# The first weight tile's rounding and split move to GpSimd, between two groups of its small loads

## The chip, the cores and the metric

The kernel runs on one core of one Trainium2 chip. The time is that of the device in microseconds (us), the median of several executions of the whole program.

## The reference, cut to what matters

Two transformer blocks stand behind each other, over 256 tokens of width 1024, all in float32. The change touches only the very start: the first layer of the first block.

```
mem_n = rmsnorm(mem, mem_norm)                       # mem: 256 x 1024
h     = rmsnorm(x, mix_norm[0])                      # x: 256 x 1024
mem_k, mem_v = split(mem_n @ w_mem_kv[0])            # 4 heads of 64 each: two column tiles of 128 for k, two for v
p     = h @ a_in[0]                                  # 3*768 columns for the gated convolution, 256 for q_mem
y_mem = softmax(q_mem @ mem_k^T / 8) @ mem_v
x     = x + concat(y_main, y_mem) @ w_o[0]           # then the feed-forward, the second layer, the second block
```

Many small vectors are inputs too: the gains of all norms, the taps of the convolution, two rows of query and key gains (a_qk_norm_2, 2 x 64), four rows lambda, and 16 meta tokens that the second block puts ahead of x.

## The kernel before

Every large product is made from split operands. A float32 matrix w is rounded to a high part w_hi, and w_lo = w - w_hi; the same for the moving side. A product is then three matmuls for each of the 8 tiles of the 1024 rows: high by high, high by low, low by high. So each weight tile has to be rounded (w_hi, by ScalarE in most places) and subtracted (w_lo, by VectorE or GpSimd) before TensorE can use it.

Weights stream through two slots (raw0 and raw1, with w_hi and w_lo for each). What is in a slot is a chunk. The first two chunks, stage mem0, hold three tiles of 128x1024 each: for chunk c the k columns of a pair of heads (q = 0), the v columns (q = 1) and the columns of a_in for q_mem (q = 2). Their six loads have a semaphore each (first_in[c][q]) and are issued by SyncE in `mixer` (line 440), with half of mem, then x, put between them.

The engines run in parallel; each has its own list of instructions in the order in which it is written, and waits on semaphores. The first 25 us go so:

- SyncE loads half of mem, tile (0,0), the other half, x, tiles (0,1), (0,2), and the second chunk's.
- TensorE (from line 1953) turns 13 times the identity onto itself into an unused bank (`fill`), turns mem in two halves and, behind each half, fills 5 more times. Then come the first product (`first_memory_tile`, line 2087: the high halves first, in a written order), the turning of x and the statistics of mem (`x_turned`, `row_stats(0)`), the second product, the statistics of x (`row_stats(1)`), the third product and the turning of the other vectors (`other_inputs`, line 1996). `mixer_part` (line 2105) says for each product which semaphore it waits for, and whether it is made by `product` (three matmuls per tile in turn) or by `heads_first` (all matmuls with w_hi, then, behind a further wait, those with w_lo).
- ScalarE (from line 893) squares mem, writes the high parts of mem times its gain, rounds tile (0,0) in the middle of these, squares x, writes the high parts of x (`gained(1, d, ...)`), and takes the inverse roots. Two of its four copies of x wait until all eight low parts of x are there (`xg_ready`, line 928).
- VectorE (from line 1379) writes the low parts of mem (`prepare(0, d, ...)`), subtracts tile (0,0) in the middle of these, writes diagonal matrices of row sums with which TensorE spreads the statistics (`spread`, line 1390), subtracts tile (0,1), spreads the sums of x, and writes the 8 low parts of x (`prepare(1, d, ...)`). Two scalings, the copies of x and the subtraction of tile (1,0) follow.
- GpSimd (from line 591) makes the constants and issues 15 small loads (`other_vectors`). Then it rounds tiles (0,1) and (0,2), subtracts (0,2), and later (1,1) and (1,2).

The semaphores that the change touches: tile_head and tile_rest (tile (c,0) rounded, subtracted), second_head and second_rest (tile (c,1)), head_ready and rest_ready (tile (c,2), and whole chunks later), vec_in (small vectors landed).

SyncE loads the third chunk into slot 0 when tile_rest, second_rest[0] and rest_ready say that the first chunk is split (`free`, line 424).

Of the kernel before, what the change touches and what calls it, by code (L numbers as in the profile page):

```python
# [21 lines left out]
F32 = mybir.dt.float32  # L22
F32R = mybir.dt.float32r
ACT = mybir.ActivationFunctionType
ALU = mybir.AluOpType
# [4 lines left out]
KT = D // P  # L30
# [7 lines left out]
HD = 64  # L38
# [69 lines left out]
def two_blocks(nc, A, out):  # L108
# [9 lines left out]
    with ctx:  # L118
# [456 lines left out]
        def _(gp):  # L575
# [29 lines left out]

            def other_vectors():
                for w, r in ((A["ffn_norm"], G_FFN), (A["final_norm"], G_FINAL), (A["ln_ffn1_2"], G_FFN1), (A["ln_mix_2"], G_LNMIX),
                             (A["ln_ffn2_2"], G_FFN2), (A["conv_w"][0], G_CONV), (A["b_latent_norm_2"][0], G_LATENT), (A["b_q_norm_2"][0], G_BQ)):
                    src = rows_of(w)
                    gp.dma_start(vecs[r:r + src.shape[0], :], src).then_inc(vec_in, 16)  # L610
                gp.dma_start(vecs2[0:1, :], A["a_subln_2"]).then_inc(vec_in, 16)
                for r in range(2):
                    for half in range(2):
                        gp.dma_start(vecs2[1 + r:2 + r, half * HD:(half + 1) * HD], A["a_qk_norm_2"][0, r:r + 1, :]).then_inc(vec_in, 16)
                gp.dma_start(metain[:, :], A["meta_tokens_2"]).then_inc(meta_in, 16)
                gp.dma_start(lamb[:, :, :], bass.AP(A["a_lambda_2"].tensor, A["a_lambda_2"].offset, [[0, P], [HD, 4], [1, HD]])).then_inc(vec_in, 16)

            other_vectors()

# [46 lines left out]
            n = KT * P  # L666
            for q, signal in ((1, second_head), (2, head_ready)):
                gp.wait_ge(first_in[0][q], 16)
                gp.tensor_copy(w_hi[0][:, q * n:(q + 1) * n], raw[0][:, q * n:(q + 1) * n]).then_inc(signal, 1)
            split(0, 2 * n, 3 * n).then_inc(rest_ready, 1)  # L670
            gp.wait_ge(second_head, 2)
# [140 lines left out]
        def _(act):  # L812
# [99 lines left out]
            for d in range(KT):  # L912
                act.wait_ge(turned, d // 2 + 1)
                gained(0, d, input_tile(d))
                if d == KT // 2 - 1:
                    first_tile_head(0, 0, tile_head)
            memory_squares(1)
# [402 lines left out]
        def _(v):  # L1320
# [74 lines left out]

            for d in range(KT // 2):
                prepare(0, d, d % 2, input_tile(d))
            split_first_tile(0)
            for d in range(KT // 2, KT):
                prepare(0, d, d % 2, input_tile(d))  # L1400
            v.wait_ge(rows_summed, 4)
            settle(v.tensor_tensor(row_sums[:, 0, :], row_sums[:, 0, :], row_sums[:, 1, :], ALU.add))
            spread(0, row_sums[:, 0, :])
            second_tile_of = slice(KT * P, 2 * KT * P)
            v.wait_ge(second_head, 1)
            v.tensor_tensor(w_lo[0][:, second_tile_of], raw[0][:, second_tile_of], w_hi[0][:, second_tile_of].bitcast(F32),
                            ALU.subtract).then_inc(second_rest[0], 1)
            v.wait_ge(rows_summed, 6)
            spread(1, row_sum)
            for d in range(KT):  # L1410
                prepare(1, d, d % 2, input_tile(KT + d))
# [487 lines left out]
        def _(pe):  # L1899
# [67 lines left out]
            for half in range(2):  # L1967
                pe.wait_ge(mem_in[half], 16)
                for n in range(half * KT // 2, (half + 1) * KT // 2):
                    turn_inputs(n, memin)  # L1970
                if half == 0:
                    fill(2)
                    pe.wait_ge(vec_first, 48)
                    turn(bank[:, 7, 0:G_FIRST], vecs[0:G_FIRST, :], G_FIRST).then_inc(vecs_turned, 1)
                fill(5)

# [19 lines left out]
            def other_inputs():  # L1996
                pe.wait_ge(vec_in, 16 * 14)
                pe.wait_ge(x_copied, 2)
                turn(bank[:, 6, 0:P], vecs[:, :])
                turn(bank[:, 6, P:P + 3], vecs2[0:3, :], 3).then_inc(vecs_turned, 1)  # L2000
                pe.wait_ge(meta_in, 16)
                for d in range(KT):
                    ins = turn(bank[:, 5, d * META:(d + 1) * META], metain[:, d * P:(d + 1) * P], META)
                ins.then_inc(meta_turned, 1)
# [100 lines left out]
            def mixer_part(stage, u, p, moving, cols, before=None, tiles=range(KT)):  # L2105

                g, n = stage.first + u, mixer_order(stage, u)
                heads = g == 0 and p == 2 or g == 2 and p == 0
                if g == 0 and p == 0:
                    first_memory_tile(bank[:, 0, 0:width(cols)], *moving)  # L2110
                    return
                if p == 0 and (stage.name == "mem0" or stage.name == "diff" and u >= 2):
                    pe.wait_ge(tile_rest, first_tiles(stage, u))
                elif g < 2 and p == 1:
                    pe.wait_ge(second_rest[g], 1)
                elif g == 1:
                    pe.wait_ge(rest_ready, 2)
                elif heads:
                    pe.wait_ge(head_ready, g + 1)
                elif p < 2:  # L2120
                    pe.wait_ge(rest_ready, g + 1)
# [6 lines left out]
                if heads:  # L2128
                    ins = heads_first(*at, lambda: pe.wait_ge(rest_ready, g + 1))
                else:  # L2130
                    ins = product(*at, 0 in tiles, KT - 1 in tiles)
# [586 lines left out]
```

## Time and profile before

| | |
|---|---|
| median of three runs | 1662.08 us (1662.07 to 1662.51) |
| profiled execution, its own time | 1662.25 us |
| its span in the profile | 1660.5 us |
| TensorE busy (matmul) | 1651.1 us, 99% |
| VectorE, ScalarE, GpSimd busy | 994.3, 863.9 and 611.2 us |

The span runs from the first to the last recorded instruction. PE is TensorE's matmul and PEld its weight loading, which overlaps it; DVE is VectorE, ACT ScalarE, POOL GpSimd, SP SyncE. A row of a timeline gives the start, the duration, the engine, the line of the kernel, the operation, out<-in, the sizes, and a count where like instructions are merged. In brackets stands how long the engine was idle before it, and what ended that.

### The profile page before, as it was taken

Reading aid. Unit: us, or ns where it says so; the run is one execution under the profiler, and the core shown is the slowest. Engines: PE = TensorE matmul, PEld = TensorE weight load, DVE = VectorE, ACT = ScalarE, POOL = GpSimd, SP = SyncE. Lnnn points to the kernel's source line nnn. Section 1 sums busy time; section 2 is a strip of 40 time slices with the busy share of each in tenths; the row PEclk is TensorE's granted clock in tenths of the full one; section 3 lists DMA queues with packets and bytes.
Section 4 is the critical chain, followed back from the end, with each engine's and each line's share of the span. In section 5 each row is a group of like instructions: output and inputs, shape, how many; then the busy total and the mean of one; then the engine's idle time right before and its main releaser. Section 6 shows DMA issues by size and latency. Waiting matters only on the chain.

```text
span 1660.5 us, 34023 instructions
## 1 busy us (share of the span) xinstructions
PE 1651.1 (99%) x12906; PEld 1597.9 (96%) x12906; DVE 994.3 (60%) x1376; ACT 863.9 (52%) x1322; POOL 611.2 (37%) x494
## 2 busy tenths in 40 slices
PE   9999999999999999999999999999999999999999
PEld 8999998999999899999999999999999998899997
DVE  6785556656655656545567755455554559775544
ACT  7355454455554554443477654444445347765542
POOL 7124334354333543333332233333333525333320
PEclk9999999999999999999999999999999999999999
DMA  9568767553777756666544566666656632466673
GB/s 244 157 169 251 228 191 206 153 140 107 221 230 209 192 161 182 174 180 174 153 121 109 142 188 176 179 176 178 184 171 176 180 99 65 134 182 196 179 200 104
DMA packets 540288, 284.83 MB, mean 172 GB/s; under 512 B 12665, under 2 KB 534512, under 8 KB 540208
## 3 DMA queue, kind: packets, MB, share of 16 engines
q1 hardware_dynamic: 539296, 282.37, 61.3%
q0 software_dynamic: 848, 1.33, 0.4%
q8 instruction: 56, 0.92, 0.2%
q14 instruction: 24, 0.20, 0.0%
q10 hardware_dynamic: 64, 0.02, 0.0%
HBM read 281.29 MB, written 5.53 MB: 173 GB/s over the span
## 4 chain that ended last, share of the span: by engine, by line
PE 94%; DVE 3%; ACT 1%; DMA 1%; POOL 0%; issue 0%; SPq 0%; ACTq 0%; DVEq 0%
PE bank L1910 24%; PE bank L1912 24%; PE bank L1911 24%; PE bank L2620 7%; PE bank L2631 3%; PE bank L1926 1%; PE bank L1922 1%; PE bank L1923 1%; PE bank L1950 1%; DMA raw<-in_w_mem_kv 1%; PE bank L2227 0%; PE bank L2635 0%; DVE w_lo L1337 0%; PE bank L2452 0%; PE bank L2060 0%
## 5 line engine op out<-in xcount | busy, mean ns | idle before, releaser
L1910 PE MATMUL bank<-xg_hi,w_hi 128*128 128x256 f32 (+1 forms) x2504 | 717.9, 287 | 0.0
L1912 PE MATMUL bank<-xg_hi,w_lo 128*128 128x256 f32 (+1 forms) x2504 | 714.4, 285 | 0.0
L1911 PE MATMUL bank<-xg_lo,w_hi 128*128 128x256 f32 (+1 forms) x2504 | 712.6, 285 | 0.0
L1910 PEld LDWEIGHTS bank<-xg_hi,w_hi 128*128 128x128 f32 x2504 | 472.2, 189 | 2.1 <-POOL w_lo L588 0.4
L1912 PEld LDWEIGHTS bank<-xg_hi,w_lo 128*128 128x128 f32 x2504 | 472.4, 189 | 0.0
L1911 PEld LDWEIGHTS bank<-xg_lo,w_hi 128*128 128x128 f32 x2504 | 471.1, 188 | 0.5
L693 POOL TENSOR_TENSOR up<-gate,up 128x256 f32<-128x256 f32 (+1 forms) x132 | 185.3, 1404 | 391.7 <-ACT gate L1256 391.4
L1343 DVE TENSOR_TENSOR w_lo<-raw,w_hi 128x1024 fp32r<-128x1024 f32 x132 | 161.7, 1225 | 244.2 <-ACT w_hi L843 244.2
L834 ACT ACTIVATE w_hi<-raw 128x2816 fp32r<-128x2816 f32 (+3 forms) x74 | 172.7, 2334 | 191.3 <-PE bank L1912 102.4
L1337 DVE TENSOR_TENSOR w_lo<-raw,w_hi 128x2816 fp32r<-128x2816 f32 (+3 forms) x68 | 196.8, 2894 | 105.5 <-ACT w_hi L834 105.4
L846 ACT ACTIVATE w_hi<-raw 128x1024 fp32r<-128x1024 f32 x132 | 139.6, 1058 | 124.9 <-PE bank L1912 120.3
L630 POOL TENSOR_TENSOR ssq<-ssq,sq 128x272 f32<-128x272 f32 (+1 forms) x56 | 121.8, 2175 | 220.5 <-ACT sq L858 210.8
L2620 PE MATMUL bank<-act_both,w_hi 128*128 128x512 f32 x528 | 178.5, 395 | 0.0
L1349 DVE TENSOR_TENSOR w_lo<-raw,w_hi 128x1024 fp32r<-128x1024 f32 x131 | 160.2, 1223 | 22.8 <-ACT w_hi L846 22.6
L1258 ACT ACTIVATE act_both<-up 128x256 f32 (+3 forms) x132 | 56.0, 425 | 221.4 <-POOL up L693 221.4
L843 ACT ACTIVATE w_hi<-raw 128x1024 fp32r<-128x1024 f32 x132 | 138.8, 1052 | 18.1 <-PE bank L1912 12.9
L695 POOL TENSOR_TENSOR act_both<-up,act_both 128x256 f32 (+1 forms) x132 | 100.4, 760 | 103.6 <-ACT act_both L1258 103.6
L588 POOL TENSOR_TENSOR w_lo<-raw,w_hi 128x1024 fp32r<-128x1024 f32 (+3 forms) x28 | 84.7, 3036 | 136.2 <-ACT w_hi L834 58.2
L1910 PE MATMUL bank<-act_both,w_hi 128*128 128x272 f32 x462 | 133.1, 288 | 0.0
L1911 PE MATMUL bank<-act_both,w_hi 128*128 128x272 f32 x462 | 133.1, 288 | 0.0
L1912 PE MATMUL bank<-act_both,w_lo 128*128 128x272 f32 x462 | 132.6, 287 | 0.0
L2631 PE MATMUL bank<-act_both,w_lo 128*128 128x256 f32 x462 | 130.3, 282 | 0.0
(403 smaller groups left out, 2669.6 us busy)
## 6 DMA issues: line engine op xcount, KB each, us to landing
raw<-in_ffn_wi SPq DMA_DIRECT2D x176, 512.0 KB, 3.9
raw<-in_ffn_wo SPq DMA_DIRECT2D x32, 1408.0 KB, 7.1
raw<-in_w_gate SPq DMA_DIRECT2D x44, 512.0 KB, 3.9
raw<-in_w_up SPq DMA_DIRECT2D x44, 512.0 KB, 4.9
raw<-in_w_down SPq DMA_DIRECT2D x16, 1408.0 KB, 7.1
raw<-in_a_w_in SPq DMA_DIRECT2D x24, 512.0 KB, 5.3
raw<-in_a_in SPq DMA_DIRECT2D x20, 512.0 KB, 6.1
raw<-in_w_o SPq DMA_DIRECT2D x16, 512.0 KB, 4.7
```

Source lines behind the costliest of these rows:

```text
L693: gp.tensor_tensor(up, gate, up, ALU.mult).then_inc(act_full, 1)
L834: act.activation(w_hi[slot][:, 0:stage.size], raw[slot][:, 0:stage.size], ACT.Copy).then_inc(head_ready, 1)
L843: act.activation(w_hi[slot][:, GATE], raw[slot][:, GATE], ACT.Copy).then_inc(gate_head, 1)
L846: act.activation(w_hi[slot][:, UP], raw[slot][:, UP], ACT.Copy).then_inc(head_ready, 1)
L1337: v.tensor_tensor(w_lo[slot][:, 0:n], raw[slot][:, 0:n], w_hi[slot][:, 0:n].bitcast(F32), ALU.subtract).then_inc(rest_ready, 1)
L1343: v.tensor_tensor(w_lo[slot][:, GATE], raw[slot][:, GATE], w_hi[slot][:, GATE].bitcast(F32), ALU.subtract).then_inc(gate_rest, 1)
L1349: v.tensor_tensor(w_lo[slot][:, UP], raw[slot][:, UP], w_hi[slot][:, UP].bitcast(F32), ALU.subtract).then_inc(rest_ready, 1)
L1910: mm(to, lhsT=w_hi[slot][:, w], rhs=hi[:, k, cols], start=start and i == 0, stop=False)
L1911: mm(to, lhsT=w_hi[slot][:, w], rhs=lo[:, k, cols], start=False, stop=False)
L1912: ins = mm(to, lhsT=w_lo[slot][:, w], rhs=hi[:, k, cols], start=False, stop=stop and i == len(order) - 1)
L2620: mm(to.rearrange("p (a b) -> p a b", a=2), lhsT=w, rhs=f.both[:, :, k, f.act_cols], start=start, stop=False)
L2631: ins = mm(to[:, 0:n], lhsT=w_lo[slot][:, w], rhs=f.hi[:, k, f.act_cols], start=False, stop=k == FT - 1)
```

## The change

Five things change, all before the third product.

1. GpSimd rounds tile (0,0) and subtracts it, with the signals that ScalarE and VectorE gave before; those two lose their instructions for it.
2. GpSimd's small loads are in two groups: five norm vectors stay ahead of the first tile, and the rest is issued between the first tile's subtraction and the second tile's rounding. The two rows of a_qk_norm_2, each wanted twice, come in one transfer in place of four, so 12 loads are issued in place of 15, and the wait for them counts 11 in place of 14.
3. VectorE writes the first two low parts of x ahead of its subtraction of tile (0,1).
4. The second product (g == 0, p == 1) goes through `heads_first`: it starts at second_head and waits for second_rest ahead of its matmuls with w_lo.
5. The five fills behind the second half of mem go.

```diff
--- before.py
+++ after.py
@@ -603,19 +603,21 @@
             settle(gp.memset(vis[0:HD, KEYS_A + TOK - HD:LOGB], NEG))
             gp.sem_inc(consts, 1)
 
-            def other_vectors():
-                for w, r in ((A["ffn_norm"], G_FFN), (A["final_norm"], G_FINAL), (A["ln_ffn1_2"], G_FFN1), (A["ln_mix_2"], G_LNMIX),
-                             (A["ln_ffn2_2"], G_FFN2), (A["conv_w"][0], G_CONV), (A["b_latent_norm_2"][0], G_LATENT), (A["b_q_norm_2"][0], G_BQ)):
+            def norm_vectors(*named):
+                for w, r in named:
                     src = rows_of(w)
                     gp.dma_start(vecs[r:r + src.shape[0], :], src).then_inc(vec_in, 16)
+
+            def other_vectors():
+                norm_vectors((A["conv_w"][0], G_CONV), (A["b_latent_norm_2"][0], G_LATENT), (A["b_q_norm_2"][0], G_BQ))
                 gp.dma_start(vecs2[0:1, :], A["a_subln_2"]).then_inc(vec_in, 16)
-                for r in range(2):
-                    for half in range(2):
-                        gp.dma_start(vecs2[1 + r:2 + r, half * HD:(half + 1) * HD], A["a_qk_norm_2"][0, r:r + 1, :]).then_inc(vec_in, 16)
+                gp.dma_start(vecs2[1:3, :].rearrange("r (a n) -> r a n", n=HD),
+                             bass.AP(A["a_qk_norm_2"].tensor, A["a_qk_norm_2"].offset, [[HD, 2], [0, 2], [1, HD]])).then_inc(vec_in, 16)
                 gp.dma_start(metain[:, :], A["meta_tokens_2"]).then_inc(meta_in, 16)
                 gp.dma_start(lamb[:, :, :], bass.AP(A["a_lambda_2"].tensor, A["a_lambda_2"].offset, [[0, P], [HD, 4], [1, HD]])).then_inc(vec_in, 16)
 
-            other_vectors()
+            norm_vectors((A["ffn_norm"], G_FFN), (A["final_norm"], G_FINAL), (A["ln_ffn1_2"], G_FFN1), (A["ln_mix_2"], G_LNMIX),
+                         (A["ln_ffn2_2"], G_FFN2))
 
             def clear_ssq(e):
                 gp.wait_ge(stats_done, e)
@@ -664,9 +666,13 @@
                         gp.tensor_tensor(gated_ssq, gated_ssq, gated_sq[:, s, :], ALU.add).then_inc(ssq_ready, 1)
 
             n = KT * P
-            for q, signal in ((1, second_head), (2, head_ready)):
+            for q, signal in ((0, tile_head), (1, second_head), (2, head_ready)):
                 gp.wait_ge(first_in[0][q], 16)
                 gp.tensor_copy(w_hi[0][:, q * n:(q + 1) * n], raw[0][:, q * n:(q + 1) * n]).then_inc(signal, 1)
+                if q == 0:
+                    gp.wait_ge(tile_head, 1)
+                    gp.tensor_tensor(w_lo[0][:, 0:n], raw[0][:, 0:n], w_hi[0][:, 0:n].bitcast(F32), ALU.subtract).then_inc(tile_rest, 1)
+                    other_vectors()
             split(0, 2 * n, 3 * n).then_inc(rest_ready, 1)
             gp.wait_ge(second_head, 2)
             gp.tensor_tensor(w_lo[1][:, n:2 * n], raw[1][:, n:2 * n], w_hi[1][:, n:2 * n].bitcast(F32),
@@ -912,8 +918,6 @@
             for d in range(KT):
                 act.wait_ge(turned, d // 2 + 1)
                 gained(0, d, input_tile(d))
-                if d == KT // 2 - 1:
-                    first_tile_head(0, 0, tile_head)
             memory_squares(1)
             act.wait_ge(x_in, 16)
             act.wait_ge(rows_summed, 4)
@@ -1393,21 +1397,20 @@
                     ins = v.tensor_scalar(diag[:, e, t, :], ident[:, :], sums[:, t:t + 1], None, ALU.mult)
                 ins.then_inc(diag_ready, 1)
 
-            for d in range(KT // 2):
-                prepare(0, d, d % 2, input_tile(d))
-            split_first_tile(0)
-            for d in range(KT // 2, KT):
+            for d in range(KT):
                 prepare(0, d, d % 2, input_tile(d))
             v.wait_ge(rows_summed, 4)
             settle(v.tensor_tensor(row_sums[:, 0, :], row_sums[:, 0, :], row_sums[:, 1, :], ALU.add))
             spread(0, row_sums[:, 0, :])
             second_tile_of = slice(KT * P, 2 * KT * P)
+            for d in range(2):
+                prepare(1, d, d % 2, input_tile(KT + d))
             v.wait_ge(second_head, 1)
             v.tensor_tensor(w_lo[0][:, second_tile_of], raw[0][:, second_tile_of], w_hi[0][:, second_tile_of].bitcast(F32),
                             ALU.subtract).then_inc(second_rest[0], 1)
             v.wait_ge(rows_summed, 6)
             spread(1, row_sum)
-            for d in range(KT):
+            for d in range(2, KT):
                 prepare(1, d, d % 2, input_tile(KT + d))
             def copy_x():
 
@@ -1972,7 +1975,7 @@
                     fill(2)
                     pe.wait_ge(vec_first, 48)
                     turn(bank[:, 7, 0:G_FIRST], vecs[0:G_FIRST, :], G_FIRST).then_inc(vecs_turned, 1)
-                fill(5)
+                    fill(5)
 
             def row_stats(e):
 
@@ -1994,7 +1997,7 @@
                 row_stats(0)
 
             def other_inputs():
-                pe.wait_ge(vec_in, 16 * 14)
+                pe.wait_ge(vec_in, 16 * 11)
                 pe.wait_ge(x_copied, 2)
                 turn(bank[:, 6, 0:P], vecs[:, :])
                 turn(bank[:, 6, P:P + 3], vecs2[0:3, :], 3).then_inc(vecs_turned, 1)
@@ -2105,14 +2108,16 @@
             def mixer_part(stage, u, p, moving, cols, before=None, tiles=range(KT)):
 
                 g, n = stage.first + u, mixer_order(stage, u)
-                heads = g == 0 and p == 2 or g == 2 and p == 0
+                heads = g == 0 and p > 0 or g == 2 and p == 0
                 if g == 0 and p == 0:
                     first_memory_tile(bank[:, 0, 0:width(cols)], *moving)
                     return
                 if p == 0 and (stage.name == "mem0" or stage.name == "diff" and u >= 2):
                     pe.wait_ge(tile_rest, first_tiles(stage, u))
-                elif g < 2 and p == 1:
-                    pe.wait_ge(second_rest[g], 1)
+                elif g == 0 and p == 1:
+                    pe.wait_ge(second_head, 1)
+                elif g == 1 and p == 1:
+                    pe.wait_ge(second_rest[1], 1)
                 elif g == 1:
                     pe.wait_ge(rest_ready, 2)
                 elif heads:
@@ -2126,7 +2131,7 @@
                     pe.wait_ge(parts_read, 2 * n - 1 + p)
                 at = (bank[:, p, 0:width(cols)], g % 2, p * KT * P, moving, cols, tiles, before)
                 if heads:
-                    ins = heads_first(*at, lambda: pe.wait_ge(rest_ready, g + 1))
+                    ins = heads_first(*at, lambda: pe.wait_ge(second_rest[0], 1) if (g, p) == (0, 1) else pe.wait_ge(rest_ready, g + 1))
                 else:
                     ins = product(*at, 0 in tiles, KT - 1 in tiles)
                 if KT - 1 in tiles:
```

## Rows read from the trace of the kernel before

**Rows 1.** The page: busy time, and granted clock in the 40 slices.

```profile
PE 1651.1 (99%) x12906; PEld 1597.9 (96%) x12906; DVE 994.3 (60%) x1376; ACT 863.9 (52%) x1322; POOL 611.2 (37%) x494
...
PEclk9999999999999999999999999999999999999999
```

**Rows 2.** Chain that ended last, 10 to 23 us: start, duration, engine and line.

```profile
13.11 1.05 POOL w_hi L669
...
14.18 1.22 DVE w_lo L1406
15.41 1.18 DVE diag L1393 x2
16.58 3.14 DVE xg_lo L1360 x8
...
21.72 1.14 DVE w_lo L1387
...
22.91 0.38 PE bank L1910
```

**Rows 3.** Timelines of TensorE's weight loads and matmuls, 7 to 19 us.

```profile
8.52 0.86 PEld L1950 LDWEIGHTS bank<-ident,memin 128*128 128x128 f32 x8 [1.08 <-DMA memin<-in_mem]
...
9.45 0.71 PE L1950 MATMUL bank<-ident 128*128 128x128 f32 x5
...
14.66 0.61 PE L1983 MATMUL bank<-diag,ones 128*128 128x128 f32 x4
15.46 0.39 PE L1910 MATMUL bank<-mg_hi,w_hi 128*128 128x256 f32 x1 [0.19 <-DVE w_lo L1406]
...
18.42 0.61 PE L1983 MATMUL bank<-diag,ones 128*128 128x128 f32 x4
```

**Rows 4.** Timeline of GpSimd, 4 to 25 us.

```profile
4.01 0.68 POOL L610 DMA_DIRECT2D vecs<-in_ffn_norm  x1 [0.70 <-POOL vis L603]
...
8.68 1.94 POOL L614 DMA_DIRECT2D vecs<-in_a_qk_norm  x4
...
11.09 0.59 POOL L616 DMA_DIRECT2D lamb<-in_a_lambda  x1
...
15.19 1.13 POOL L669 CAST w_hi<-raw 128x1024 fp32r<-128x1024 f32 x1 [1.03 <-DMA raw<-in_a_in]
16.40 2.44 POOL L588 TENSOR_TENSOR w_lo<-raw,w_hi 128x1024 fp32r<-128x1024 f32 x1
22.34 2.75 POOL L672 TENSOR_TENSOR w_lo<-raw,w_hi 128x1024 fp32r<-128x1024 f32 x1 [3.50 <-ACT w_hi L902]
```

**Rows 5.** DMA issues from 1.3 to 1.35 us: what, queue, size, us to landing.

```profile
raw<-in_w_mem_kv SPq DMA_DIRECT2D x1, 512.0 KB, 5.9
```

**Rows 6.** Timeline of ScalarE, 8 to 18 us.

```profile
8.68 1.08 ACT L902 ACTIVATE w_hi<-raw 128x1024 fp32r<-128x1024 f32 x1
...
14.63 3.01 ACT L863 ACTIVATE xg_hi<-bank,gains 128x256 fp32r<-128x256 f32 x8
```

**Rows 7.** Timeline of VectorE, 12 to 17 us.

```profile
12.69 0.48 DVE L1393 TENSOR_SCALAR diag<-ident,row_sums 128x128 f32<-128x128 f32 x2
...
15.33 1.26 DVE L1393 TENSOR_SCALAR diag<-ident,row_sum 128x128 f32<-128x128 f32 x2
```

**Rows 8.** Timelines of GpSimd and VectorE, at 84 us and from 932 to 945.

```profile
83.92 4.66 POOL L588 TENSOR_TENSOR w_lo<-raw,w_hi 128x2048 fp32r<-128x2048 f32 x1 [36.79 <-ACT w_hi L834]
...
84.15 4.71 DVE L1500 TENSOR_TENSOR cy<-cy,qkv 128x256 f32<-128x256 f32 x1
...
932.84 2.28 DVE L1337 TENSOR_TENSOR w_lo<-raw,w_hi 128x2048 fp32r<-128x2048 f32 x1
935.04 3.81 DVE L1360 SCALAR_TENSOR_TENSOR xg_lo<-x,gains,xg_hi 128x272 fp32r<-128x272 f32 x4
...
944.28 0.90 DVE L1360 SCALAR_TENSOR_TENSOR xg_lo<-x,gains,xg_hi 128x272 fp32r<-128x272 f32 x2
...
933.25 5.30 POOL L630 TENSOR_TENSOR ssq<-ssq,sq 128x272 f32<-128x272 f32 x4 [17.05 <-ACT sq L858]
```

## The prediction, made before the changed kernel was run

> **What bounds the kernel now.** I read the page first: TensorE is busy for 1651.1 of 1660.5 us [rows 1]. It has next to no idle time to give back once the weights flow, so a change in the first stage counts by how much it moves the moment from which TensorE runs without stopping, and that shift is then carried to the end. So I went to the chain that ended last for the first 23 us [rows 2], and then to each engine's timeline around it.
>
> The chain there is not TensorE's. It goes from the landing of the second weight tile (13.1) to GpSimd's rounding of it, 1.05 us, to VectorE's subtraction that makes its low part (14.18, 1.22 us), to the two diagonal matrices of x's row sums (15.41, 1.18 us), to the eight low parts of x (16.58, 3.14 us, so 0.39 us each; they end at 19.72), and over two scalings and the copies of x to the low part of the next chunk's first tile (21.72 to 22.86). TensorE's next memory product waits for that at 22.91. From 19.72 to 22.91 everything hangs on the last low part of x: VectorE's copies follow it, ScalarE's copies of tiles 6 and 7 wait for it, and ScalarE's second inverse root stands behind those copies. So **the number to work out is the end of the eighth low part of x, now 19.72**.
>
> On TensorE itself the second product starts at 15.46 after an idle 0.19 us [rows 3]; its row statistics began at 14.66 and took 0.61, so it had been ready from about 15.2. That stall, some 0.2 us at the start of a product, is all that the reordering of the second product could win by itself.
>
> **Part by part.**
>
> *Five filling transposes of ident go.* They stand at 9.45, between the turning of the second half of mem and the first product, and at 0.11 us of weight loading each (0.86 for the eight at 8.52) took 0.54 us [rows 3]. TensorE gets to the first product, to x and to the row statistics some 0.5 us sooner, and is free at about 14.6. What it meets there is the second tile, below; so worth 0 at the end. They were also what kept TensorE working; the clock is dealt with under the rivals.
>
> *GpSimd does the first tile.* Five issues stay ahead of it. All 15 issues ran from 4.01 to 11.68 [rows 4], 0.51 us each, so five end at about 6.7. The first tile lands 5.9 us after its issue at 1.31 [rows 5], at 7.2. The rounding costs 1.04 (to 8.25), then the gap of 0.08 that stands between a rounding and a subtraction (15.19 + 1.13 to 16.40), then the subtraction, 2.44 [rows 4], to 10.75. TensorE wants the first tile's high part at 9.4 (there at 8.25) and its low part 12 matmuls later; at the pace of the second product, 24 from 15.46 to 18.42 [rows 3], that is 10.9 (there at 10.75): no stall, with 0.15 us to spare. ScalarE is rid of 1.08 us at 8.68 [rows 6] and VectorE of a subtraction as long as that of 14.18, 1.22 us [rows 2]; neither was on the chain there.
>
> *Seven issues behind it.* 15 become 12, and seven of these now stand between the subtraction and the second tile's rounding. The first behind a computing instruction costs 0.68 (the one at 4.01), six more 0.51: 3.7 us, from 10.75 to 14.5. The two gain rows as one transfer of four pieces are not in the trace: the least is one issue, 0.485 (a quarter of 1.94), the most four, 1.94. I take one, since the issue of lamb with its 128 rows costs 0.59, hardly more than one of a single row. The second tile lands at 13.1 as before, but GpSimd is busy issuing until 14.5. **The rounding ends at 15.5, not 14.16: 1.4 us later.** TensorE, now content with the high part, starts the second product at 15.6 against 15.46. What the heads-first order and the missing fills won is paid here.
>
> *Two low parts of x first.* ScalarE's high parts of x start at 14.63, 0.38 us each [rows 6]; the first two are there at 15.4, or up to 1.08 sooner. So VectorE has done two low parts between 15.1 and 16.2. That takes 0.79 us off what follows the diagonals: six are left, 2.36 us.
>
> *What now runs side by side.* This decides. Before, the third tile landed at 15.17, so VectorE's subtraction of the second tile (14.18) had GpSimd idle beside it [rows 2, 4]. Now the third tile has landed by the time that GpSimd ends the second rounding (15.5), so the third rounding follows without a gap, ahead of VectorE's subtraction, which needs a semaphore from it. In the trace these do not overlap freely. The diagonals at 15.33 took 1.26, those at 12.69 with GpSimd idle 0.48 [rows 7], and they ended 0.27 us after GpSimd's rounding did (16.32 and 16.59) [rows 4]. At 84.15 a product of two SBUF tensors on VectorE, 256 columns, took 4.71 us where 1024 columns take 1.22 [rows 2]: it started inside a GpSimd subtraction that began at 83.92 and took 4.66, and both ended together [rows 8]. The other way round, GpSimd's subtraction at 22.34 took 2.75, ending 2.24 after VectorE's subtraction (22.85) did [rows 2, 4]. The low parts of x read one operand from PSUM and are not held up: 0.39 each beside the GpSimd subtraction of 16.40.
>
> Who is next when both wait? At 932.84 VectorE subtracts until 935.12; GpSimd waits with its sum from 933.25; VectorE's next instruction stands right behind. It took 0.95 us (3.81 for four) where it takes 0.45 beside an idle GpSimd (0.90 for two at 944.28) [rows 8]: the waiting GpSimd went first, then they took turns. The Trainium skill ("SBUF — State Buffer", section "Who interferes with whom") says that the shared port pair is held for the whole instruction, that a VectorE instruction with two SBUF inputs contends with GpSimd's reads, and that issue order decides who blocks; the trace agrees (4.71 us for 256 columns). By that page GpSimd's subtraction, issued before the diagonals, goes first here too; without the page's contention the sum would be that of the third rival.
>
> **The sum.** Second rounding ends 15.54. Third rounding, 1.04: 16.58. VectorE's subtraction of the second tile waits for it and ends 1.15 later (1.22 less its start-up): 17.73. GpSimd's subtraction of the third tile has waited since 16.66, runs now and ends 2.24 later: 19.97. The diagonals wait for it and end 0.27 later: 20.24. Six low parts of x: 22.60. Against 19.72 that is **+2.9 us**. TensorE would end the high half of its second product at about 17.6, wait little for 17.73, end the product at 18.8, and stand idle until the diagonals at 20.2 (where the statistics of x ran at 18.42 before [rows 3]). Its third product then runs at the pace of the low parts. Behind 22.60 the same steps follow as behind 19.72, at the same distances, so the product of 22.91 starts at 25.8. The next chunk's load waits for the third tile's low part (18.84 before, now 19.97): it moves by 1.1 us and its use by 2.9, so it costs nothing.
>
> The profiled execution took 1662.25 us for its span of 1660.5; the median of three runs is 1662.08, so I add the shift to 1662.1: 1665.0.
>
> **Rivals.**
>
> 1. *VectorE keeps its turn* (chance 0.20): the diagonals, right behind its subtraction in its own queue, go ahead of GpSimd's waiting subtraction. 17.73 + 0.41 for two diagonals + 2.36 = 20.50, so +0.8: 1662.9. For it: their start-up overlaps the instruction ahead. Against it: 935.04, where just that lost.
>
> 2. *The four-piece issue costs as four* (0.07): GpSimd is 1.45 us later with the second tile, TensorE stands at it, and all else follows: +4.35, 1666.4. Against it: the 0.59 of 128 rows. The same figure stands for TensorE losing its clock in the idle 1.4 us behind the second product (now granted at nine tenths or more in every slice [rows 1]); after an idle 1.08 us before 8.52 the transposes kept 0.11 us each [rows 3].
>
> 3. *The other side: no port is contended where it matters* (0.08). If the third rounding and VectorE's subtraction run side by side, the place is 15.6: subtraction to 16.8, diagonals to 17.2, six low parts to 19.6. That is 0.15 us sooner than now, 1661.9, not slower. It decides at the start of VectorE's second-tile subtraction: under 1.3 us long and it holds. The doubled 1.26 of the diagonals and 84.15 speak against it.
>
> That the change doesn't do what it says is no rival of weight: each moved instruction is in the queue that the diff puts it in.
>
> **How the numbers follow.** The forecast (0.65) is +2.9, give or take 0.7 for the issues (0.3 either way), the hand-overs at the port, and the later chain, where small waits may take some of it: its own range is 1664.3 to 1665.8. Adding rival 1, the range is 1662.7 to 1665.9; rivals 2 and 3 and a tail of the forecast stay outside, under 2 in 10. A change under 0.2%, 3.3 us, is about what a measurement of this kernel can't tell from none. The forecast is 0.17%, just inside. Of its 0.65 about 0.16 lies beyond 1665.4; with rival 2 that makes 0.23 for slower. Faster by 0.2% would need 3.3 us that no step of the first stage can give: 0.02. The same: 0.75.
>
> **What would show it.** GpSimd's second rounding should end at 15.4 to 15.8. VectorE's subtraction of the second tile should be seen with about 2 us in place of 1.22, the first diagonal with over 2 us, the subtraction of the third tile on GpSimd with over 3. TensorE should idle over 1 us before the statistics of x, and the last low part of x should end near 22.6. I am wrong if the first diagonal takes under 1 us (rival 1), if the second-tile subtraction takes 1.2 (rival 3), or if the low parts end at 22.6 and the whole does not move.

## The result, and the profile after

The changed kernel takes 1664.79 us (median of 22 executions, 1664.34 to 1666.0); the kernel before, run beside it 22 times, 1662.47. The ratio is 1.0015, 95% interval 1.0009 to 1.002. So it is slower by some 2.3 us: under the 0.2% up to which the prediction called a change the same, but clear of zero. The profiled execution's span is 1663.0 us where it was 1660.5: +2.5.

The page's first lines, to be read against [rows 1]: TensorE is busy for 1.0 us more although five transposes are gone, and its clock is granted as before.

```profile
span 1663.0 us, 34010 instructions
...
PE 1652.1 (99%) x12901; PEld 1598.4 (96%) x12901; DVE 994.2 (60%) x1375; ACT 862.7 (52%) x1321; POOL 613.4 (37%) x493
...
PEclk9999999999999999999999999999999999999999
```

The chain that ended last, from 16 to 26 us (start, duration, engine and line), answers to [rows 2]. The lines have moved by a few: L1409 is the subtraction of the second tile, L1397 the diagonals, L1364 the low parts of x, L1391 the subtraction of the next chunk's first tile.

```profile
16.16 1.20 DVE w_lo L1409
17.37 2.51 DVE diag L1397 x2
19.88 2.35 DVE xg_lo L1364 x6
...
24.23 1.14 DVE w_lo L1391
...
25.41 0.39 PE bank L1913
```

The diagonals hold the chain for 2.51 us where they held it for 1.18. The last low part of x ends at 22.23 (19.72 before), and the product that stood at 22.91 starts at 25.41. Both are 2.5 us later, as much as the whole kernel.

GpSimd's timeline, against [rows 4]. It shows the first tile's rounding and subtraction, the first, the four-piece and the last of the seven issues, two roundings without a gap, and the subtraction of the third tile, 3.23 us where it took 2.44 (it asks at 16.36, while VectorE's subtraction runs until 17.37).

```profile
7.09 1.04 POOL L671 CAST w_hi<-raw 128x1024 fp32r<-128x1024 f32 x1 [0.43 <-DMA raw<-in_w_mem_kv]
8.21 2.38 POOL L674 TENSOR_TENSOR w_lo<-raw,w_hi 128x1024 fp32r<-128x1024 f32 x1
10.54 0.56 POOL L609 DMA_DIRECT2D vecs<-in_conv_w  x1
...
12.59 0.60 POOL L614 DMA_DIRECT2D vecs<-in_a_qk_norm  x1
...
13.67 0.59 POOL L617 DMA_DIRECT2D lamb<-in_a_lambda  x1
14.25 2.02 POOL L671 CAST w_hi<-raw 128x1024 fp32r<-128x1024 f32 x2
16.36 3.23 POOL L588 TENSOR_TENSOR w_lo<-raw,w_hi 128x1024 fp32r<-128x1024 f32 x1
```

VectorE's, against [rows 7]. Of the two diagonals at 17.29 one took 2.39 us and the other 0.27.

```profile
15.29 0.88 DVE L1364 SCALAR_TENSOR_TENSOR xg_lo<-bank,gains,xg_hi 128x256 fp32r<-128x256 f32 x2 [2.33 <-ACT xg_hi L869]
16.08 1.29 DVE L1409 TENSOR_TENSOR w_lo<-raw,w_hi 128x1024 fp32r<-128x1024 f32 x1
17.29 2.59 DVE L1397 TENSOR_SCALAR diag<-ident,row_sum 128x128 f32<-128x128 f32 x2
```

TensorE's, against [rows 3]: it starts the second product at 15.36 (15.46 before), ends it at 18.6 and stands for 1.30 us before the statistics of x, 19.93 in place of 18.42.

```profile
15.36 0.39 PE L1925 MATMUL bank<-mg_hi,w_hi 128*128 128x256 f32 x1
...
17.42 1.21 PE L1929 MATMUL bank<-mg_hi,w_lo 128*128 128x256 f32 x8
19.93 0.71 PE L1986 MATMUL bank<-diag,ones 128*128 128x128 f32 x4 [1.30 <-DVE diag L1397]
```

### The profile page after: what moved, and what is told of

Read it like the earlier page. It is cut to its first block, busy times and chain, and to the rows that moved or that the text cites. A ratio compares the mean times of both kernels' runs of the same rounds, so it can differ in the third digit from the quotient of the medians.

```text
span 1663.0 us, 34010 instructions
## 1 busy us (share of the span) xinstructions
PE 1652.1 (99%) x12901; PEld 1598.4 (96%) x12901; DVE 994.2 (60%) x1375; ACT 862.7 (52%) x1321; POOL 613.4 (37%) x493
## 4 chain that ended last, share of the span: by engine, by line
PE 94%; DVE 2%; ACT 2%; POOL 0%; issue 0%; DMA 0%; SPq 0%; ACTq 0%; POOLq 0%; DVEq 0%
PE bank L1913 24%; PE bank L1915 24%; PE bank L1914 24%; PE bank L2625 7%; PE bank L2636 3%; PE bank L1953 2%; PE bank L1929 1%; PE bank L1926 1%; PE bank L1925 1%; PE bank L2232 0%; PE bank L2640 0%; PE bank L2457 0%; DVE w_lo L1341 0%; DMA raw<-in_w_out 0%; ACT w_hi L840 0%
```

## The experiments

Medians are of 11 executions (of 7 in the second), those of the kernel before beside them of 14 to 33; "above" is the difference of the medians. A difference of one kernel from the one before is uncertain by some 0.09% or 1.5 us in the intervals. The changed kernel and experiments 2, 3 and 6 stand clear of zero; for the others the traces tell more than the times.

In the expectations, "port theory" is the prediction's account: certain instructions of VectorE and GpSimd that work on SBUF, the on-chip memory with the tiles, do not run side by side, and one waits until the other's instruction has ended. "Lateness" is the rival that the time is lost because GpSimd rounds the second tile later.

**1. The diagonals ahead of GpSimd's subtraction.** The changed kernel with

```diff
+            gp.wait_ge(diag_ready, 2)
             split(0, 2 * n, 3 * n).then_inc(rest_ready, 1)
```

> The changed kernel with one wait more: GpSimd's subtraction of the third tile waits for the two diagonals of x's row sums. Port theory (the diagonals lose 2.2 us behind that subtraction, which holds the port that they need): the diagonals take 0.5 us instead of 2.59, start at 17.3 as now, the last low part of x ends at 20.2 instead of 22.23, and the time falls by about 2.0 us against the changed kernel, to 0.5 us above the kernel before. Rival, lateness (the loss comes from GpSimd rounding the second tile 1.1 us later, behind its seven loads): that rounding is as late as before, so the time stays about 2.5 us above the kernel before.

1663.04 us against 1662.56, +0.5 (ratio 1.0002, 0.9993 to 1.0011). GpSimd's rounding of the second tile is as late as in the changed kernel (it starts at 14.29), and 1.8 us of the loss are gone. VectorE's and GpSimd's timelines show the diagonals at 0.48 us and the low parts from 17.71; they end at 20.15:

```profile
16.19 1.22 DVE L1410 TENSOR_TENSOR w_lo<-raw,w_hi 128x1024 fp32r<-128x1024 f32 x1
17.32 0.48 DVE L1398 TENSOR_SCALAR diag<-ident,row_sum 128x128 f32<-128x128 f32 x2
17.71 2.44 DVE L1365 SCALAR_TENSOR_TENSOR xg_lo<-bank,gains,xg_hi 128x256 fp32r<-128x256 f32 x6
...
14.29 2.03 POOL L671 CAST w_hi<-raw 128x1024 fp32r<-128x1024 f32 x2
17.89 2.40 POOL L588 TENSOR_TENSOR w_lo<-raw,w_hi 128x1024 fp32r<-128x1024 f32 x1 [1.57 <-DVE diag L1398]
```

So the loss lies in the order at that one place. What stays, 0.4 us, comes from the subtraction of the second tile, which ends at 17.41, 2.0 us later than before (15.40); the two low parts already done and the undisturbed diagonals give back 0.8 us each. The port has hardly a part in that: the subtraction took 1.22 us, as long as alone. VectorE came to it at 16.19, behind the two low parts, and the third rounding was over at 16.32.

**2. Two low parts first, alone.** The kernel before with

```diff
+            for d in range(2):
+                prepare(1, d, d % 2, input_tile(KT + d))
             v.wait_ge(second_head, 1)
...
-            for d in range(KT):
+            for d in range(2, KT):
                 prepare(1, d, d % 2, input_tile(KT + d))
```

> The kernel before with one part of the change alone: VectorE writes two low parts of x ahead of its subtraction of the second tile. Port theory: VectorE comes to that subtraction at 16.2 instead of 14.18, waits out GpSimd's rounding of the third tile (to 16.32), ends at 17.5; GpSimd's subtraction runs then, the diagonals behind it end at about 20.0, the last low part at 22.3: 2.6 us slower than the kernel before, as much as the whole change. Lateness rival: GpSimd rounds the second tile at 13.1 as before, so at most the 0.8 us of the two low parts could come, and 0 is likelier.

1667.17 against 1662.56, +4.6 (1.0027, 1.0015 to 1.0038). The port was one cause of three, and neither the order nor the size was as I expected. VectorE reached its subtraction at 16.83, 2.65 us later than before (14.18), because the two low parts ahead of it waited for ScalarE's high parts until 16.04; the gains came later in this execution (7.58). By then GpSimd's subtraction had begun (16.02). VectorE's took 2.61 us behind it, 1.4 more than alone. TensorE, which waits for it in the old order, stood 3.67 us:

```profile
16.04 0.88 DVE L1360 SCALAR_TENSOR_TENSOR xg_lo<-bank,gains,xg_hi 128x256 fp32r<-128x256 f32 x2 [1.52 <-ACT xg_hi L863]
16.83 2.61 DVE L1408 TENSOR_TENSOR w_lo<-raw,w_hi 128x1024 fp32r<-128x1024 f32 x1
...
14.89 1.04 POOL L669 CAST w_hi<-raw 128x1024 fp32r<-128x1024 f32 x1 [0.90 <-DMA raw<-in_a_in]
16.02 2.35 POOL L588 TENSOR_TENSOR w_lo<-raw,w_hi 128x1024 fp32r<-128x1024 f32 x1
...
19.50 0.39 PE L1912 MATMUL bank<-mg_hi,w_hi 128*128 128x256 f32 x1 [3.67 <-DVE w_lo L1408]
```

TensorE's second product starts 4.0 us late (19.50, 15.46 before), and the third cause, its clock, adds 1.5. In the table by stretches the granted clock is the number behind the five engines' busy times. It falls to 0.50, the lower of its two levels (1.2 of 2.4 GHz), at about 20.4, after that idle time and while the engine is busy again; the second product takes 4.5 us (19.50 to 23.96) in place of 3.0. From there TensorE does not stop, and the product that stood at 22.91 starts at 28.12, 5.2 us late, as much as the span of this execution (1665.7). The low parts of x end at 22.2, 2.5 us late, and no longer set the time.

```profile
20.00:21.00 1.00, 1.00 (x8) 1.00 (x8) 1.00 (x4) 0.50 (x2) 0.00 (x0) 0.72 0.24 61
21.00:22.00 1.00, 1.00 (x7) 1.00 (x6) 1.00 (x4) 0.00 (x0) 0.00 (x0) 0.50 0.95 273
...
23.00:24.00 1.00, 1.00 (x7) 1.00 (x7) 0.00 (x0) 0.00 (x0) 0.00 (x0) 0.57 1.15 339
```

**3. The two low parts behind again.** The changed kernel with that one edit undone (all eight behind the diagonals).

> The changed kernel with all eight low parts of x behind the diagonals again. Port theory: VectorE's subtraction of the second tile still waits out GpSimd's rounding of the third (to 16.3), the diagonals still end near 19.9, and eight low parts follow in place of six: end at 23.0, so 0.8 us slower than the changed kernel, 3.3 above the kernel before. Rival, order (the two low parts moved ahead are what costs, by bringing VectorE late to the subtraction): VectorE starts it at 15.3 again, and the loss of 2.5 us goes.

1665.61 against 1662.56, +3.05 (1.0018, 1.0009 to 1.0027), 0.7 above the changed kernel's 2.3. VectorE's subtraction starts 0.85 us sooner and ends hardly sooner, at 17.26, for it waits out the third rounding:

```profile
15.23 2.03 DVE L1407 TENSOR_TENSOR w_lo<-raw,w_hi 128x1024 fp32r<-128x1024 f32 x1 [2.85 <-POOL w_hi L671]
17.19 2.59 DVE L1397 TENSOR_SCALAR diag<-ident,row_sum 128x128 f32<-128x128 f32 x2
19.70 3.21 DVE L1364 SCALAR_TENSOR_TENSOR xg_lo<-bank,gains,xg_hi 128x256 fp32r<-128x256 f32 x8
```

So the two low parts first are worth 0.7 us in the changed kernel, by the traces (they end at 22.91 here and at 22.23 there); the times agree, but their intervals overlap. In the kernel before the same edit costs 4.6. It has both signs, by what GpSimd does at that moment and by TensorE's order: in the old order TensorE waits for the whole subtraction ahead of its first matmul, in the new one only ahead of those with w_lo.

**4. TensorE's part alone.** The kernel before with `heads = g == 0 and p > 0 or ...`, the waits that go with it, and five fills fewer.

> The kernel before with TensorE's part of the change alone: the second product starts on the high weights, and the five fills behind the second half of mem are gone. Port theory with the chain over VectorE: TensorE starts the second product at 14.6 to 15.2 instead of 15.46, and the last low part of x ends at 19.7 as before, so the time is the same within 0.3 us. Rival, TensorE's start: every 0.1 us sooner at the second product is kept, 0.5 to 0.8 us faster.

1662.60 against 1662.56, 0.0 (0.9991 to 1.0009). The low parts end at 19.95. In this trace the gains were copied at 7.74, TensorE started the first product at 10.58 (9.91 before) and the second at 15.74 (15.46 before), so the early start never came; the times say only that TensorE's part is worth less than some 1.5 us either way. The diagonals met GpSimd at 15.54 as before; here the rounding, waiting since 14.92 for VectorE's subtraction, went first, and the diagonal right behind that subtraction waited:

```profile
14.41 1.22 DVE L1406 TENSOR_TENSOR w_lo<-raw,w_hi 128x1024 fp32r<-128x1024 f32 x1
15.54 1.26 DVE L1393 TENSOR_SCALAR diag<-ident,row_sum 128x128 f32<-128x128 f32 x2
...
14.92 1.61 POOL L669 CAST w_hi<-raw 128x1024 fp32r<-128x1024 f32 x1 [0.97 <-DMA raw<-in_a_in]
```

**5. The third rounding waits for the diagonals.** Experiment 4 with

```diff
                 gp.wait_ge(first_in[0][q], 16)
+                if q == 2:
+                    gp.wait_ge(diag_ready, 2)
```

> The kernel before with TensorE's part of the change (heads first in the second product, no five fills) and one wait more: GpSimd's rounding of the third tile waits for the diagonals of x. Port theory: the diagonals at 15.4 take 0.5 us in place of 1.26, the low parts end near 19.0 in place of 19.7, 0.8 us sooner. TensorE then sets the pace: it had 0.1 us to spare at 22.91 and wins what its earlier second product gives, so 0.3 to 0.7 us faster than the kernel before. Rival: the diagonals' 1.26 us was hidden behind something else, and nothing moves.

1662.82 against 1662.61, +0.2 (0.9992 to 1.001): no gain. The diagonals do take 0.47 us and the low parts end at 19.19, 0.5 sooner. But TensorE's first product started at 10.34 (9.91 before), after a wait of 0.84 us for low parts of mem, and TensorE went from there without a stop. With the early start gone, the shorter chain is of next to no use: the product that stood at 22.91 starts at 22.83. The span of this execution is 0.4 us longer all the same (1660.9), so differences of that size also arise later in the kernel. The expectation's second half failed.

**6. The diagonals first of all.** The changed kernel with `spread(1, row_sum)` ahead of the two low parts.

> The changed kernel with the diagonals of x ahead of the two low parts and of the second tile's subtraction, so that they ask for the port at 14.5, inside GpSimd's second rounding (14.25 to 15.27), with the third right behind it. If the two engines take turns, as at 935.04 in the trace of the kernel before: the diagonals run at 15.3, the last low part ends at 20.0, and the time is 0.3 to 0.5 us above the kernel before. If GpSimd keeps the port over two instructions that stand back to back: the diagonals end at 16.5, VectorE comes to the second tile's subtraction at 17.3, inside GpSimd's subtraction (from 16.4), ends it at 19.9, TensorE's second product stands still for it, and the time is 3 to 5 us above the kernel before.

1665.61 against 1662.61, +3.0 (1.0016, 1.0007 to 1.0025). GpSimd kept the port. Of the two diagonals the first, at 14.25, took 0.29 and the second 2.08: it stood from 14.45, just after the first rounding had begun, until both had ended at 16.44. VectorE's subtraction then came inside GpSimd's (2.75 us), and TensorE stood 2.37 us for it. Its next chunk starts at 26.63, 3.7 us late, while the low parts end only 2.6 us late (22.33); the clock has a part in that (last section):

```profile
14.25 2.28 DVE L1397 TENSOR_SCALAR diag<-ident,row_sum 128x128 f32<-128x128 f32 x2 [1.61 <-ACT row_sq L925]
...
17.23 2.75 DVE L1411 TENSOR_TENSOR w_lo<-raw,w_hi 128x1024 fp32r<-128x1024 f32 x1
...
14.41 2.03 POOL L671 CAST w_hi<-raw 128x1024 fp32r<-128x1024 f32 x2
16.53 2.37 POOL L588 TENSOR_TENSOR w_lo<-raw,w_hi 128x1024 fp32r<-128x1024 f32 x1
...
20.04 2.08 PE L1929 MATMUL bank<-mg_hi,w_lo 128*128 128x256 f32 x8 [2.37 <-DVE w_lo L1411]
```

**7. The diagonals on ScalarE.** The changed kernel without `spread(1, row_sum)` on VectorE, and behind ScalarE's eight `gained(1, ...)`:

```diff
+            act.wait_ge(diag_ready, 1)
+            act.wait_ge(rows_summed, 6)
+            for t in range(2):
+                ins = act.activation(diag[:, 1, t, :], ident[:, :], ACT.Copy, scale=row_sum[:, t:t + 1])
+            ins.then_inc(diag_ready, 1)
```

> The changed kernel with the diagonals of x made by ScalarE behind its eight high parts of x, so that VectorE has no such instruction. Port theory (only VectorE's instructions of certain kinds contend with GpSimd; the low parts, with one operand in PSUM, do not): the low parts follow the second tile's subtraction at 17.4 beside GpSimd's subtraction and end at 19.8, 2.4 us sooner than in the changed kernel: the time of the kernel before, give or take 0.3 us. Rival, lateness of the second tile's rounding: 2.5 us above the kernel before, as now.

1662.53 against 1662.61, -0.1 (0.999 to 1.0008): the whole loss is gone, with GpSimd's second rounding at 14.60, even 0.35 us later than in the changed kernel. That rules out lateness. GpSimd's subtraction is as long as there (3.26), since it waits for VectorE's (to 17.71); beside it the six low parts take 0.4 us each as ever:

```profile
15.95 1.76 DVE L1414 TENSOR_TENSOR w_lo<-raw,w_hi 128x1024 fp32r<-128x1024 f32 x1
17.64 2.43 DVE L1369 SCALAR_TENSOR_TENSOR xg_lo<-bank,gains,xg_hi 128x256 fp32r<-128x256 f32 x6
...
16.71 3.26 POOL L588 TENSOR_TENSOR w_lo<-raw,w_hi 128x1024 fp32r<-128x1024 f32 x1
```

**8. The diagonals on ScalarE in the kernel before**, with TensorE's part of the change.

> The kernel before with TensorE's part of the change and the diagonals of x made by ScalarE behind its eight high parts of x. Port theory: nothing on VectorE contends between 15.4 and the low parts; they follow ScalarE's high parts and end at 18.5 in place of 19.7; the chain over VectorE is then 1.2 us early, and TensorE, which goes without a stop from its second product on, sets the end: 0.3 to 0.7 us faster than the kernel before. Rival: with TensorE continuous from 15.4 nothing is won, 0.

1663.07 against 1662.61, +0.5 (1.0003, 0.9994 to 1.0012): no gain either. The gains were copied at 7.88 in this trace; ScalarE was at x's diagonals only at 18.34, and TensorE waited 0.61 us for the inverse root behind them. The low parts ended at 19.6, not 18.5.

**9. No two instructions meet.** The changed kernel with the diagonals on ScalarE, the second tile's subtraction ahead of all low parts, and the loads of the meta tokens and of lambda behind GpSimd's second rounding.

> The changed kernel, rearranged so that no two instructions meet at the port before the low parts of x: the diagonals of x on ScalarE behind its high parts, VectorE's subtraction of the second tile ahead of all eight low parts, and the loads of the meta tokens and of lambda between GpSimd's second and third rounding (so the second ends near 14.2, the third near 16.4). Port theory: VectorE subtracts the second tile from 14.3 to 15.5 undisturbed, the low parts follow ScalarE and end near 18.3; TensorE starts its second product at 15.2 and sets the pace: 0.2 to 0.8 us faster than the kernel before, the best of all. Rival: as in the two attempts before, TensorE's own sequence from the landing of the gains leaves nothing, 0 within 0.3 us.

1662.33 against 1662.76, -0.4 (0.9998, 0.9989 to 1.0007): the lowest median of all kernels, but the interval includes a ratio of 1. VectorE's subtraction takes 1.23 us, the low parts end at 18.7. Of the 1.0 us won there TensorE keeps nothing: it waits 0.59 us for the inverse root before the statistics of x and 0.41 for lambda, issued late at 14.72, and the product that stood at 22.91 starts at 23.00.

```profile
14.34 1.23 DVE L1416 TENSOR_TENSOR w_lo<-raw,w_hi 128x1024 fp32r<-128x1024 f32 x1 [1.78 <-POOL w_hi L673]
...
18.14 0.68 PE L1991 MATMUL bank<-diag,ones 128*128 128x128 f32 x4 [0.59 <-ACT lnv L888]
...
22.08 0.48 PE L1958 MATMUL bank<-ident,vecs 128*128 128x128 f32 x2 [0.41 <-DMA lamb<-in_a_lambda]
```

**10. The kernel before once more**, for its trace.

> The kernel before once more, for its trace: in the traces so far VectorE copies the first gains between 6.7 and 7.9 us, which no theory of the port explains. If that is the landing of three small vectors and differs from execution to execution, this one may show another time than 7.01 for the same code, with the diagonals at 1.2 us again and GpSimd's instructions where they were.

1662.19 us in its one execution. The gains are copied at 7.22 (7.01 in the first trace of the same code), so that time does differ between executions, and the diagonals of x take 1.26 us again. Those of mem, at 12.89, took 1.31 here, since they met the second rounding:

```profile
12.89 1.31 DVE L1393 TENSOR_SCALAR diag<-ident,row_sums 128x128 f32<-128x128 f32 x2
...
15.29 1.26 DVE L1393 TENSOR_SCALAR diag<-ident,row_sum 128x128 f32<-128x128 f32 x2
```

The expectation supposes that the landing of the three vectors is the reason. The traces show that it is only a part. TensorE turns the vectors behind the first half of mem and two fills. These are its weight loads for mem and for the vectors, in the kernel before (first two rows) and in the changed kernel:

```profile
5.48 0.86 PEld L1950 LDWEIGHTS bank<-ident,memin 128*128 128x128 f32 x8 [0.55 <-DMA memin<-in_mem]
...
6.73 0.13 PEld L1950 LDWEIGHTS bank<-ident,vecs 32*128 32x128 f32 x1 [0.17 <-DMA vecs<-in_mem_norm]
...
5.33 1.57 PEld L1953 LDWEIGHTS bank<-ident,memin 128*128 128x128 f32 x8 [0.41 <-DMA memin<-in_mem]
...
7.49 0.14 PEld L1953 LDWEIGHTS bank<-ident,vecs 32*128 32x128 f32 x1 [0.17 <-issue]
```

In four traces (before, experiments 3, 9 and this one; copies at 6.73 to 7.22) the profile shows a wait for the vectors, in the other eight it shows none. In the four with the latest copies (the changed kernel, experiments 1, 4 and 8; 7.74 to 7.89) the eight transposes of mem take 1.97 us, where they take 1.10 to 1.17 in the three earliest. TensorE is still at half its later pace there: the weight loads stand 0.21 us apart, as those of the first fills do, in place of 0.11. The granted clock reads 1.00 over the whole stretch. But each trace's record of it begins only where the pace doubles (at 5.48 us in the kernel before, 7.26 in the changed kernel), so that this is the step between the two levels of the clock is likely and not shown.

## Why the prediction was right, and where not

*TensorE's own stall is worth nothing.* Not contradicted, but hardly tested: experiment 4 measured 0.0, within 1.5 us. The step to "free at about 14.6" was wrong; in the changed kernel TensorE was free at 15.2, as before. The gains were copied at 7.78 (7.01 before), since TensorE was slow with the first half of mem (experiment 10), and the first product waited for low parts of mem until 9.98. I had read their time from one trace as if it were fixed.

*GpSimd does the first tile.* Right: rounded at 8.13 (8.25 said), subtracted at 10.59 (10.75). The low part was no wait for TensorE.

*The seven issues cost 3.7 us, and the second rounding is late.* They took 3.72 (10.54 to 14.26); the four-piece issue took 0.60, so rival 2 falls. The rounding ended about 15.3, just outside the 15.4 to 15.8 that I had named as the sign, 1.1 us late and not 1.4: everything ahead of it ran 0.2 sooner. But this delay was the condition of the loss, not its cause. It sets the third rounding right behind the second; experiments 1 and 7 keep it and lose little or nothing.

*Who goes first at the port.* Right, and the step that carries the result. GpSimd's subtraction, waiting since 16.36, went ahead of the diagonals, which took 2.59 us. Experiments 1 and 7 take away that meeting in two ways and with it 1.8 and 2.4 us. Rivals 1 (the diagonals keep their turn) and 3 (no contention where it matters) fall with the row of 17.29. The sign that I had given for rival 3 was ill chosen: by "under 1.3 us long and it holds" the second tile's subtraction, with 1.29, would speak for it, but that row only shows that VectorE asked late. One reading was rough too: at 84.15 the two did not end together, VectorE ended 0.28 us behind GpSimd (88.86 and 88.58), which is the same hand-over as at the diagonals. The Trainium skill ("SBUF — State Buffer", section "Who interferes with whom") has a VectorE instruction with two SBUF inputs contend with GpSimd's reads, says that tensor_scalar, the diagonals' operation, can contend, and that an instruction with at most one SBUF input, outside the two-port modes, does not, which is the case of the low parts; the runs agree on all three (2.61 us in experiment 2, 2.39 for the diagonal, 0.4 for a low part).

*The sum.* +2.9 was said, +2.5 is in the span and +2.3 in the medians. The term that was mis-sized is the end of the second tile's subtraction: 17.73 said, 17.37 measured, since both roundings were 0.3 us sooner. VectorE's subtraction shows 1.29 us and not about 2, because VectorE came to it only at 16.08, 0.2 us before the port was free. From there on each step ran as said: 2.2 us of GpSimd's subtraction, 0.29 to the end of the diagonals (0.27 said), 2.35 for six low parts (2.36 said).

*From the last low part to the end.* Right: 22.23 to 25.41 is 3.18 us, 19.72 to 22.91 was 3.19, and the shift came through 1640 us of nearly continuous TensorE unchanged.

*The clock.* I held a loss of the clock for a rival of 0.07, after the idle time behind the second product. It stayed at 1.00 there (1.30 us idle). Two experiments show that it is not far off: idle times of 3.67 and 2.37 us went with over 3 us at 0.50, and in experiment 2 that cost 1.5 us. The 1.45 beyond the forecast that I had put on this rival comes close by luck: it was borrowed from the four-piece issue, and no row had a price for the clock.

What stays open are the differences up to 0.5 us in experiments 4, 5, 8 and 9: their intervals all hold zero, and the time at which the gains are ready moves each trace by as much or more. No run tells why TensorE's pace doubles earlier in one execution than in another.

## What to carry to other kernels

Where VectorE and GpSimd both work on SBUF, list for each meeting who asks first and what stands behind the loser: one diagonal of 0.28 us placed behind a GpSimd subtraction took 2.39 us, far more than the stall that the change was to remove. A move that fills an engine's idle time elsewhere may turn two instructions that came apart into two that meet, so the price of a reordering (here +4.6 or -0.7 us for the same two low parts) has to be taken from the timelines of both engines, and of the one that waits for them. And before work is taken off a chain, look how far behind it TensorE is: 0.5 and 1.0 us won there (experiments 5 and 9) were worth nothing measurable, with TensorE 0.1 us behind.

## What the runs showed of the hardware that was not expected

- GpSimd instructions that stand back to back keep the port from a waiting VectorE: the second diagonal of experiment 6 asked at 14.45, inside the first of two roundings, and got nothing until the second had ended. Where GpSimd has to wait between two instructions, VectorE gets in: in the changed kernel the rounding ends at 16.27, GpSimd's subtraction, which waits for its signal, starts at 16.36, and VectorE's subtraction ends first, at 17.37.
- A waiting GpSimd instruction goes before a VectorE instruction that stands right behind the one holding the port (experiment 4: 1.61 us for a rounding of 1.04, then 1.07 for the diagonal of 0.28).
- After 3.67 us without matmuls the granted clock went to 0.50 some 0.9 us into the next product, and stayed there for 3.4 us while TensorE was fully busy; 1.30 us left it at 1.00. In experiment 6, idle for 2.37 us before 20.04, it was at 0.50 when the matmuls began:

```profile
20.00:21.00 1.00, 0.96 (x4) 0.97 (x5) 1.00 (x3) 0.00 (x0) 0.00 (x0) 0.50 0.05 15
...
22.00:23.00 1.00, 1.00 (x7) 1.00 (x7) 1.00 (x5) 0.63 (x2) 0.00 (x0) 0.50 1.08 302
```

- TensorE does its first matmuls at half pace (weight loads 0.21 us apart, later 0.11), and the pace doubles at times from 5.2 to 7.6 us in twelve traces. VectorE's copy of the gains, which waits for TensorE, comes at 6.73 us in the earliest of them and at 7.89 in the latest, though the loads are issued at the same times.
